# Second block of x in four chunks, decay logits later, quarter chunks on SP's queue

## The chip, the cores and the metric

One Trainium2 chip, a program on all 8 of its cores, every core with its own engines (PE or TensorE for matmuls, DVE, ACT, POOL, and SP, which only issues transfers) and its own 16 DMA engines. The cores don't exchange data. The time of an execution is that of the slowest core, in microseconds (us).

## The reference, cut to what matters

One layer of a hybrid sequence model on 2048 latent tokens and 256 context tokens, width 1024: an adaptive RMSNorm, one input projection, retention and mLSTM in both directions, an output projection, a gated MLP. What the change touches are the first steps:

```python
mod = (jax.nn.silu(cond) @ w_ada + b_ada)      # 6 vectors of 1024: sh1, sc1, g1, sh2, sc2, g2
h = rms_norm(x, norm1_g) * (1 + sc1) + sh1
proj = h @ w_in                                # keys, values, gates of both head groups
log_gamma = jax.nn.log_sigmoid(ret_decay_logit)
log_f = jax.nn.log_sigmoid(gates[:, 1])        # forget gates of the mLSTM
```

All is float32; a product is computed as three products of rounded parts (high and low).

## The kernel before, in words

Each of seven cores owns 294 latent tokens, the eighth the context. A core first folds all tokens that it does not own into states (`other_tokens`, until about 463 us), then projects its own tokens, attends, and runs output projection and MLP. The change touches `other_tokens` alone.

**Passes.** The 14 tiles of 128 other tokens are taken in 7 passes of two tiles (`PAIRS`, p = 0 to 6). A pass needs a block of x of 8 x 260 columns, normalised: ACT squares it in two halves (`square`, L412), DVE sums each half (`sum_tiles`, L674) and joins them (L677), PE sums over partitions (`sum_squares`, L564), DVE averages (`average`, L681), POOL takes the power (L925), PE spreads the result (`spread_norms`, L78), DVE multiplies (`normalise`, L686), ACT applies scale and shift (`modulate`, L426) and rounds (`round_h`, L435), DVE takes the low part (`split`, L692). The normalisation of block p+1 is done during pass p: its sum_squares stands on PE behind the product of ("rv", 1), its spread_norms behind ("mk", 1).

**Jobs of a pass on PE, in order:** gate, rk 0, rv 0, rk 1, rv 1, mk 0 to 3, mv 0, mv 1, and two transposes T. Five banks hold the results. The gate rows go through a small tile `gtmp` (ACT, L504), four small transfers on ACT's queue into `grows` (L509), three activations with two table loads (`soften`, L458 to L462), and three DVE operations (`gate_rows`, L722 to L726). In the last pass a scan over all rows follows (L733). All of this stands, on DVE, ahead of `rotate(1)`, the weighing of rv 1 (L815) and `average`.

**The start.** The first two sixths of the modulation, sh1 and sc1, come in 8 slots of 1 MB (`load_modulation(k)`, three slots in memory, so slot k waits for DVE's sums of slot k-3, `sum_modulation`, L757). The weights come in 8 pieces of 1 MB (`load_piece(i)`; pieces 0 to 3 are chunks for the first five jobs). Pass 0 computes these five jobs chunk by chunk (`stream`): chunk c needs slots 2c and 2c+1, piece c rounded by ACT (L417) and split by DVE (L775), and x modulated, rounded and split. After chunk 0, ACT computes log sigmoid of 8 decay logits (L475 to L479), waiting for six small constants; DVE waits for it ahead of slot 2. After chunk 1, ACT computes 16 small exponentials (L485, L486). The whole block 1 of x is loaded once all of block 0 has been split (`load_x(1)`), and is squared and summed after the streamed jobs.

**The later modulation.** The other four sixths come as 96 quarter chunks of 128 KB (`load_quarters`, two buffers, L448), issued from ACT's queue between its operations; each waits until DVE has summed the quarter two before it (`sum_quarters`, L712). An engine that issues a transfer runs its instructions in order, so a wait ahead of an issue holds all behind it.

**SP's queue** has everything else: the start in a fixed order (L353 to L376), then in each pass load_x(p+1), the values' stores (L390), tables of the next pass (L320 to L327) and the keys' stores (L399).

Of the kernel before, what the change touches and what calls it, by code (L numbers as in the profile page):

```python
# [24 lines left out]
P = 128  # L25
# [150 lines left out]
def other_tokens(nc, a, s, keep, out):  # L176
# [19 lines left out]
    with ExitStack() as ctx:  # L196
# [38 lines left out]
        gtmp = ssum[0:NG, 0:2 * P]  # L235
# [8 lines left out]
        rowmask = stage[:, 1, 3 * W + 2 * P:4 * W]  # L244
        rkpre, rk = stage[:, 2, 0:W], stage[:, 2, W:2 * W]
# [9 lines left out]
        first_loaded, wg_loaded = m.sem("first_loaded"), m.sem("wg_loaded")  # L255
# [47 lines left out]
        def width(g):  # L303
            return columns(g).stop - columns(g).start

        @block.sync
        def _(sp):
# [7 lines left out]

            def load_tables(p):
# [55 lines left out]
            load_piece(5)  # L372
            load_x(1)
# [32 lines left out]
        def _(act):  # L406
            def square(g):
                at = columns(g)
                act.wait_ge(x_loaded, 16 * (min(g, PAIRS) + 1))
                for c in range(2):  # L410
                    act.wait_ge(ssum_ready, 2 * g + c)
                    act.activation(sq[:, :, 0:width(g)], x[:, c * KT // 2:(c + 1) * KT // 2, at], ACT.Square).then_inc(squared, 1)  # L412
# [29 lines left out]
            def load_quarters(i):  # L442

                for q in range(2 * i, min(2 * i + 2, QUARTERS)):
                    c, part = divmod(q, D // QUARTER)
                    if q >= 2:
                        act.wait_ge(quarter_sum, q - 1)
                    act.dma_start(ada[:, q % 2, :], a["w_ada"][2 * KT + c, :, part * QUARTER:(part + 1) * QUARTER]  # L448
                                  ).then_inc(ada_loaded[q % 2], 16)

# [20 lines left out]
            def decays(c):  # L471

                if c == 0:
                    act.wait_ge(const_loaded, 16 * 6)
# [5 lines left out]
                if c == 1:  # L480
# [14 lines left out]
            split_weights(5)  # L495
            for p in range(PAIRS):
# [6 lines left out]
                act.wait_ge(ssq_ready, p + 1)  # L503
                act.activation(gtmp.rearrange("p (t n) -> p t n", t=2), src, ACT.Identity, bias=gbias[0:NG, 0:1]).then_inc(act_read, 1)  # L504
                act.wait_ge(*read_of(p, "gate"))
                act.wait_ge(grows_zeroed, 1)
                for g in range(4):
                    at = slice(g // 2 + 2 * p * P, g // 2 + 2 * (p + 1) * P)
                    act.dma_start(grows[32 * g:32 * g + HEADS, at], gtmp[g * HEADS:(g + 1) * HEADS, :]).then_inc(rows_loaded, 16)  # L509
                if p == 0:  # L510
                    load_quarters(0)
                for t in range(2):
# [15 lines left out]
                load_quarters(POINTS * p + 2)  # L528
                load_quarters(POINTS * p + 3)
                modulate(p + 1)  # L530
                load_quarters(POINTS * p + 4)
# [4 lines left out]
                load_quarters(POINTS * p + 5)  # L536
# [5 lines left out]
                load_quarters(POINTS * p + 6)  # L542
# [12 lines left out]
                load_quarters(POINTS * p + 7)  # L555
# [110 lines left out]
        def _(dve):  # L666
            def sum_tiles(g):
                dve.wait_ge(ssq_ready, g)
                dve.wait_ge(xn_ready, g)
                if 0 < g < GROUPS - 1:  # L670
                    dve.wait_ge(rows_loaded, 64 * g)
                for c, dst in enumerate((ssum, half)):
                    dve.wait_ge(squared, 2 * g + c + 1)
                    dve.tensor_reduce(dst[:, 0:width(g)], sq[:, :, 0:width(g)].rearrange("p k n -> p n k"), AX_X, ALU.add  # L674
                                      ).then_inc(ssum_ready, 1)
                dve.wait_ge(ssum_ready, 2 * g + 2)
                dve.tensor_tensor(ssum[:, 0:width(g)], ssum[:, 0:width(g)], half[:, 0:width(g)], ALU.add).then_inc(halves, 1)  # L677

# [103 lines left out]
            for c in range(CHUNKS):  # L782
                if c:
                    sum_modulation(2 * c)
                    sum_modulation(2 * c + 1)
# [3 lines left out]
                if c == 0:  # L789
                    dve.wait_ge(lg_act, 3)  # L790
                    dve.tensor_scalar(keep["lg"][:, :], logit[:, :], 0.0, None, ALU.min).then_inc(lg_dve, 1)
                    dve.wait_ge(lg_dve, 1)
                    dve.tensor_tensor(keep["lg"][:, :], keep["lg"][:, :], lgabs[:, :], ALU.subtract).then_inc(lg_dve, 1)
# [9 lines left out]
            split_weights(5)  # L803
            for p in range(PAIRS):
# [48 lines left out]
                sum_tiles(p + 1)  # L853
# [1523 lines left out]
```

## Time and profile before

| | us |
|---|---|
| median of the runs (3: 1064.06 to 1065.75) | 1064.14 |
| profiled execution, its own time | 1062.43 |
| span of its slowest cores (1 and 3) | 1060.3 |
| spans of the other cores | 1040.5 to 1055.1 |
| PE busy in the span (core 3) | 917.9 (87%) |
| DVE, ACT, POOL busy | 571.0, 368.6, 97.0 |

The table is from the page of core 3. The page's slices of PE are low in three places of the first 500 us: the first four slices (the start, to about 106 us), one slice at about 120 us, and slices from 424 us on (end of `other_tokens` and the change to the next stage). Between them PE is at 9 tenths at full granted clock. An engine's idle time counts only where PE, or whatever ends the stage, waits for it.

### The profile page before, as it was taken

How to read it: one execution, taken by the hardware profiler on the slowest of the kernel's cores; microseconds unless marked ns; L12 is line 12 of the kernel's file. 1: busy time of each engine (PE TensorE's matmuls, PEld its weight loads, DVE VectorE, ACT ScalarE, POOL GpSimd, SP SyncE). 2: the span in 40 equal slices, each digit the busy share in tenths (PEclk: the TensorE clock that was granted, in tenths of full speed). 3: DMA queues.
4: the chain of work that ended last, by engine and by line, in shares of the span. 5: the costliest groups of instructions: out<-in, count | busy, mean ns of one | idle time of the engine just before them, and what ended most of it. 6: DMA issues, size and time to landing. Idle time of an engine off the chain costs nothing. (4 is left out here: it accounts for less than half of the span.)

```text
span 1060.3 us, 13897 instructions; the slowest of 8 cores (1040.5 to 1060.3 us)
## 1 busy us (share of the span) xinstructions
PE 917.9 (87%) x5494; PEld 821.6 (77%) x5494; DVE 571.0 (54%) x1074; ACT 368.6 (35%) x588; POOL 97.0 (9%) x51
## 2 busy tenths in 40 slices
PE   1565899999999999848898695999979899999995
PEld 1455788888888888738888693467869899999995
DVE  4567556565656556646367763332244666774342
ACT  2542424242424242245413213431023465543330
POOL 1000000000000000006533410200000000000000
PEclk9896899999999999959989886786659899999997
DMA  8682313232323231165435623000016367554431
GB/s 259 182 313 74 107 52 89 78 91 75 85 82 100 66 100 62 46 195 174 138 101 159 179 81 130 1 1 1 1 68 225 107 221 250 160 170 159 158 102 45
DMA packets 72496, 124.21 MB, mean 117 GB/s; under 512 B 8048, under 2 KB 49776, under 8 KB 71792
## 3 DMA queue, kind: packets, MB, share of 16 engines
q1 hardware_dynamic: 54096, 102.68, 30.6%
q10 hardware_dynamic: 18336, 20.66, 6.9%
q8 instruction: 43, 0.70, 0.3%
q14 instruction: 21, 0.17, 0.1%
HBM read 113.03 MB, written 10.15 MB: 116 GB/s over the span
## 5 line engine op out<-in xcount | busy, mean ns | idle before, releaser
L124 PE MATMUL oth_acc<-oth_w,oth_hT 128*128 128x512 f32 x336 | 134.5, 400 | 0.0
L123 PE MATMUL oth_acc<-oth_w,oth_hT 128*128 128x512 f32 x336 | 134.4, 400 | 0.0
L125 PE MATMUL oth_acc<-oth_w,oth_hT 128*128 128x512 f32 x336 | 134.4, 400 | 0.0
L123 PE MATMUL mlp_acc<-mlp_yT,mlp_w 128*128 128x294 f32 x320 | 99.0, 310 | 6.7 <-DVE mlp_yT L2137 4.8
L125 PE MATMUL mlp_acc<-mlp_yT,mlp_w 128*128 128x294 f32 x320 | 97.5, 305 | 0.0
L124 PE MATMUL mlp_acc<-mlp_yT,mlp_w 128*128 128x294 f32 x320 | 97.4, 304 | 0.0
L1383 POOL TENSOR_TENSOR own_w<-own_raw,own_w 128x2048 fp32r<-128x2048 f32 x15 | 68.7, 4584 | 91.9 <-ACT own_w L1115 91.9
L123 PE MATMUL mlp_acc<-mlp_fT,mlp_w 128*128 128x294 f32 x256 | 77.0, 301 | 0.0
L124 PE MATMUL mlp_acc<-mlp_fT,mlp_w 128*128 128x294 f32 x256 | 76.3, 298 | 0.0
L125 PEld LDWEIGHTS oth_acc<-oth_w,oth_hT 128*128 128x128 f32 x336 | 64.4, 192 | 15.2
L125 PE MATMUL mlp_acc<-mlp_fT,mlp_w 128*128 128x294 f32 x256 | 76.1, 297 | 0.0
L123 PEld LDWEIGHTS oth_acc<-oth_w,oth_hT 128*128 128x128 f32 x336 | 64.9, 193 | 14.3
L124 PEld LDWEIGHTS oth_acc<-oth_w,oth_hT 128*128 128x128 f32 x336 | 64.3, 191 | 14.2
L123 PEld LDWEIGHTS mlp_acc<-mlp_yT,mlp_w 128*128 128x128 f32 x320 | 62.3, 195 | 7.6 <-DVE mlp_w L2097 4.9
L426 ACT ACTIVATE x<-x,mod,gain 128x260 f32<-128x260 f32 (+1 forms) x72 | 35.5, 572 | 93.5 <-DVE x L686 89.9
L2097 DVE TENSOR_TENSOR mlp_w<-first_raw,mlp_w 128x1024 fp32r<-128x1024 f32 x36 | 44.1, 1225 | 39.9 <-ACT mlp_w L2003 39.9
L123 PE MATMUL oth_acc<-oth_hT,oth_w 128*128 128x260 f32 x224 | 65.3, 291 | 0.0
L124 PE MATMUL oth_acc<-oth_hT,oth_w 128*128 128x260 f32 x224 | 64.1, 286 | 0.0
L125 PE MATMUL oth_acc<-oth_hT,oth_w 128*128 128x260 f32 x224 | 63.9, 285 | 0.0
L2097 DVE TENSOR_TENSOR mlp_w<-mlp_raw,mlp_w 128x1024 fp32r<-128x1024 f32 x36 | 44.1, 1225 | 36.6 <-ACT mlp_w L2003 34.3
L124 PEld LDWEIGHTS mlp_acc<-mlp_yT,mlp_w 128*128 128x128 f32 x320 | 62.7, 196 | 0.0
L123 PE MATMUL own_acc<-own_hT,own_w 128*128 128x296 f32 x192 | 62.6, 326 | 0.0
(300 smaller groups left out, 2110.0 us busy)
## 6 DMA issues: line engine op xcount, KB each, us to landing
own_raw<-in_w_in SPq DMA_DIRECT2D x16, 1024.0 KB, 6.4
first_raw<-in_w_ff SPq DMA_DIRECT2D x32, 512.0 KB, 4.0
mlp_raw<-in_w_ff SPq DMA_DIRECT2D x32, 512.0 KB, 3.8
oth_ada<-in_w_ada ACTq DMA_DIRECT2D x96, 128.0 KB, 2.2
oth_stage<-in_w_ada SPq DMA_DIRECT2D x8, 1024.0 KB, 12.8
x<-in_x_other SPq DMA_DIRECT2D x7, 1040.0 KB, 8.1
oth_w_raw<-in_w_in SPq DMA_DIRECT2D x8, 512.0 KB, 11.2
oth_w_raw<-in_w_in SPq DMA_DIRECT2D x4, 1024.0 KB
```

What stands on the lines that cost most here:

```text
L123: pe.matmul(acc, left(1, k), right(0, k), start=(first and k == 0), stop=False)
L124: pe.matmul(acc, left(0, k), right(1, k), start=False, stop=False)
L125: last = pe.matmul(acc, left(0, k), right(0, k), start=False, stop=(final and k == n - 1))
L426: last = act.activation(x[:, k, columns(g)], x[:, k, columns(g)], ACT.Identity, scale=keep["gain1"][:, k:k + 1], bias=keep["mod"][:, k:k + 1])
L1383: pool.tensor_tensor(w[:, j, 1, :, :], raw[:, n % 2, :, :], w[:, j, 0, :, :].bitcast(F32), ALU.subtract).then_inc(w_lo, 1)
L2097: dve.tensor_tensor(w[:, n % RING, 1, :, :], raw_of(n), w[:, n % RING, 0, :, :].bitcast(F32), ALU.subtract).then_inc(w_lo, 1)
```

## The change

- Block 1 of x is loaded in four chunks of 260 KB (`load_second`), each as soon as the same chunk of block 0 is split. ACT squares its first half in the middle of the start (ahead of the 16 exponentials), its second half behind the rounding of piece 5; DVE sums the halves around `wdec` and the splits of pieces 4 and 5. In the pass loop the squares and sums are then left out for p = 0.
- The decay logits have a semaphore of their own. Their three activations move behind chunk 1, DVE's two operations on them between slots 4 and 5, the 16 exponentials behind chunk 2 and behind the first half of the squares. The other constants move behind slot 3.
- Pieces 1 to 4 and the slots from 3 on change places in SP's order.
- The 96 quarter loads move from ACT's queue to SP's. `load_quarters(7p+7)` stands ahead of the keys' stores and so ahead of the next load_x.
- `gtmp` no longer shares memory with the sums. The four transfers of the gate rows move on ACT from straight behind L504 to behind the take of rk 0 and, for p from 1 on, behind both halves of `square(p+1)`; `soften(p)` follows them directly.

```diff
+            def load_second(c):
+                sp.wait_ge(h_lo, c + 1)
+                k = slice(c * CK, (c + 1) * CK)
+                sp.dma_start(x[:, k, 0:PW], a["x_other"][1, :, k, :]).then_inc(half_loaded[c // 2], 16)
...
-            load_constants(const_loaded, (logit, "logit"), (gbias, "gate_bias"))
+            load_constants(logit_loaded, (logit, "logit"))
+            load_piece(1)
             load_modulation(3)
-            load_piece(1)
-            load_constants(const_loaded, (dist, "dist"), (dmask, "dmask"), (count, "count"), (keep["tdir"], "tile_dir"))
+            load_constants(const_loaded, (gbias, "gate_bias"), (dist, "dist"), (dmask, "dmask"), (count, "count"),
+                           (keep["tdir"], "tile_dir"))
             load_modulation(4)
+            load_piece(2)
             load_modulation(5)
-            load_piece(2)
+            load_second(0)
             load_modulation(6)
+            load_piece(3)
             load_modulation(7)
-            load_piece(3)
+            load_second(1)
+            load_piece(4)
+            load_second(2)
             sp.dma_start(rope[:, :, :, :], a["rope_other"][0]).then_inc(rope_loaded, 16)
-            load_piece(4)
             load_piece(5)
-            load_x(1)
+            load_second(3)
...
                 if p == 0:
                     load_tables(0)
+                    load_quarters(0)
+                for i in range(1, 6):
+                    load_quarters(POINTS * p + i)
...
+                    if t == 0:
+                        load_quarters(POINTS * p + 6)
                     if t == 0 and p + 1 < PAIRS:
                         load_tables(p + 1)
...
+                load_quarters(POINTS * p + 7)
                 for t in range(2):
                     sp.wait_ge(*read_of(p, ("T", t)))
                     sp.dma_start(s["kml"][2 * p + t], kml[t]).then_inc(k_stored, 16)
...
-                if c == 0:
-                    act.wait_ge(const_loaded, 16 * 6)
+                if c == 1:
+                    act.wait_ge(logit_loaded, 16)
...
-                if c == 1:
+                if c == 2:
+                    square(1, (0,))
+                    act.wait_ge(const_loaded, 16 * 5)
                     act.wait_ge(lg_dve, 2)
...
                     if t == 0:
-                        square(p + 1)
-                        load_quarters(POINTS * p + 1)
+                        if p:
+                            square(p + 1)
+                        act.wait_ge(*read_of(p, "gate"))
+                        act.wait_ge(grows_zeroed, 1)
+                        for g in range(4):
+                            at = slice(g // 2 + 2 * p * P, g // 2 + 2 * (p + 1) * P)
+                            act.dma_start(grows[32 * g:32 * g + HEADS, at], gtmp[g * HEADS:(g + 1) * HEADS, :]).then_inc(rows_loaded, 16)
...
+            sum_half(1, 0)
             dve.wait_ge(lg_act, 3 + 8)
...
             split_weights(4)
             split_weights(5)
+            sum_half(1, 1)
+            join_halves(1)
```

## Rows read from the trace of the kernel before

**Rows 1.** Windows, core 3: stretch, length, busy us (instructions), PEclk, DMA share, GB/s.
```profile
0.00:32.00 32.00, 4.42 (x17) 4.19 (x18) 15.73 (x19) 8.42 (x9) 4.36 (x9) 1.00 0.89 263
36.00:44.00 8.00, 3.29 (x16) 2.32 (x14) 4.72 (x9) 4.95 (x6) 0.00 (x0) 0.89 0.01 5
44.00:68.00 24.00, 16.89 (x60) 13.24 (x60) 18.62 (x30) 14.23 (x29) 0.00 (x0) 0.75 0.95 311
60.00:64.00 4.00, 4.00 (x15) 3.20 (x14) 3.80 (x10) 0.54 (x1) 0.00 (x0) 0.67 1.00 353
130.00:430.00 300.00, 293.71 (x1681) 256.38 (x1681) 172.64 (x407) 97.81 (x150) 5.65 (x6) 0.99 0.29 81
```

**Rows 2.** Timeline of PE: start, us, instruction [idle before <-releaser].
```profile
47.45 0.58 PE L123 MATMUL oth_acc<-oth_hT,wg 128*128 128x260 f32 x1 [8.16 <-DVE oth_hT L692]
58.95 0.39 PE L123 MATMUL oth_acc<-oth_hT,wg 128*128 128x260 f32 x1 [2.72 <-DVE oth_hT L692]
68.37 0.39 PE L123 MATMUL oth_acc<-oth_hT,wg 128*128 128x260 f32 x1 [1.32 <-DVE oth_hT L692]
91.35 1.44 PE L564 MATMUL oth_norm<-ones,oth_ssum 128*128 128x1 f32 x6 [16.39 <-DVE oth_ssum L677]
101.75 0.83 PE L78 MATMUL oth_norm<-ident,oth_mean 128*128 128x128 f32 x6 [0.32 <-POOL oth_mean L925]
126.13 0.56 PE L123 MATMUL oth_acc<-oth_hT,wg 128*128 128x260 f32 x1 [4.83 <-DVE oth_hT L692]
```

**Rows 3.** Timelines of ACT and DVE at the start.
```profile
35.96 0.21 ACT L475 ACTIVATE oth_lgabs<-oth_logit 128x8 f32<-128x8 f32 x1 [6.90 <-DMA tdir<-in_tile_dir]
39.24 0.17 DVE L791 TENSOR_SCALAR lg<-oth_logit 128x8 f32<-128x8 f32 x1 [8.90 <-ACT oth_lgabs L479]
63.47 1.92 ACT L417 ACTIVATE oth_w<-oth_w_raw 128x2048 fp32r<-128x2048 f32 x1 [5.86 <-DMA oth_w_raw<-in_w_in]
83.22 0.42 DVE L712 SCALAR_TENSOR_TENSOR oth_ada<-oth_ada,oth_cond 128x256 f32<-128x256 f32 x1 [2.24 <-DMA oth_ada<-in_w_ada]
```

**Rows 4.** Groups of DVE by form, 0 to 130 us: count, busy, mean ns.
```profile
L757 DVE SCALAR_TENSOR_TENSOR oth_stage<-oth_stage,oth_cond 128x1024 f32<-128x1024 f32 x16 | 18.7, 1220 | 0.0
```

**Rows 5.** Windows of the exponentials, and of DVE's work up to pass 0's averaging.
```profile
46.41:50.87 4.46, 3.42 (x10) 2.84 (x11) 4.46 (x9) 4.45 (x17) 0.00 (x0) 0.50 1.03 257
68.24:100.49 32.25, 15.73 (x86) 14.29 (x87) 22.49 (x43) 9.77 (x9) 0.00 (x0) 0.74 0.44 148
```

**Rows 6.** Timeline of ACT, first activation of soften in pass 0.
```profile
119.96 0.41 ACT L458 ACTIVATE oth_stage<-grows 64x256 f32<-64x256 f32 x1 [2.11 <-DVE oth_ada L712]
```

**Rows 7.** Timelines of ACT (ACTq issues), DVE and PE in pass 2.
```profile
185.45 2.45 ACTq L509 DMA_DIRECT2D grows<-oth_ssum  x4
199.60 0.42 ACT L458 ACTIVATE oth_stage<-grows 64x256 f32<-64x256 f32 x1
208.00 0.43 DVE L834 TENSOR_TENSOR oth_stage<-oth_stage 128x256 f32<-128x256 f32 x1 [1.63 <-PE oth_st L581]
209.27 0.15 DVE L681 TENSOR_SCALAR oth_mean<-oth_norm 128x3 f32<-128x3 f32 x1
213.48 0.73 PE L78 MATMUL oth_norm<-ident,oth_mean 128*128 128x128 f32 x6
```

**Rows 8.** Timelines of ACT, PE and DVE in pass 6.
```profile
409.43 0.42 ACT L458 ACTIVATE oth_stage<-grows 64x256 f32<-64x256 f32 x1 [0.22 <-issue]
427.08 0.62 PE L78 MATMUL oth_norm<-ident,oth_mean 128*128 128x128 f32 x4 [2.87 <-POOL oth_mean L925]
450.95 0.43 DVE L712 SCALAR_TENSOR_TENSOR oth_ada<-oth_ada,oth_cond 128x256 f32<-128x256 f32 x1 [0.76 <-DMA oth_ada<-in_w_ada]
453.76 1.04 PE L78 MATMUL oth_norm<-ident,oth_mean 128*128 128x128 f32 x4 [4.56 <-POOL oth_mean L925]
```

**Rows 9.** DMA issues, 0 to 150 us: count, KB each, median us to landing.
```profile
oth_ada<-in_w_ada ACTq DMA_DIRECT2D x19, 128.0 KB, 2.2
mlstm_keys<-oth_stage SPq DMA_DIRECT2D x2, 256.0 KB, 4.5
```

More of the change, by code:

```diff
@@ L234, in other_tokens @@
         grows = keep["grows"]
-        gtmp = ssum[0:NG, 0:2 * P]
         raw = stage[:, 0, 0:HEADS * PW]
@@ L244, in other_tokens @@
         rowmask = stage[:, 1, 3 * W + 2 * P:4 * W]
+        gtmp = rowtmp[0:NG, :]
         rkpre, rk = stage[:, 2, 0:W], stage[:, 2, W:2 * W]
@@ L254, in other_tokens @@
         cond_loaded, sig0_ready, cond_ready = m.sem("cond_loaded"), m.sem("sig0_ready"), m.sem("cond_ready")
-        first_loaded, wg_loaded = m.sem("first_loaded"), m.sem("wg_loaded")
+        first_loaded, wg_loaded, logit_loaded = m.sem("first_loaded"), m.sem("wg_loaded"), m.sem("logit_loaded")
+        half_loaded = [m.sem(f"half_loaded{i}") for i in range(2)]
         w_loaded = [m.sem(f"w_loaded{i}") for i in range(PIECES)]
@@ L314, in load_x, with load_quarters @@
                     sp.dma_start(x[:, :, :], a["x_own"]).then_inc(x_loaded, 16)
+            def load_second(c):
+                sp.wait_ge(h_lo, c + 1)
+                k = slice(c * CK, (c + 1) * CK)
+                sp.dma_start(x[:, k, 0:PW], a["x_other"][1, :, k, :]).then_inc(half_loaded[c // 2], 16)
+            def load_quarters(i):
+                for q in range(2 * i, min(2 * i + 2, QUARTERS)):
+                    c, part = divmod(q, D // QUARTER)
+                    if q >= 2:
+                        sp.wait_ge(quarter_sum, q - 1)
+                    sp.dma_start(ada[:, q % 2, :], a["w_ada"][2 * KT + c, :, part * QUARTER:(part + 1) * QUARTER]
+                                  ).then_inc(ada_loaded[q % 2], 16)
             def load_tables(p):
@@ L406, in _, with square @@
         def _(act):
-            def square(g):
+            def square(g, halves_=(0, 1)):
                 at = columns(g)
-                act.wait_ge(x_loaded, 16 * (min(g, PAIRS) + 1))
-                for c in range(2):
+                for c in halves_:
+                    if g == 1:
+                        act.wait_ge(half_loaded[c], 32)
+                    else:
+                        act.wait_ge(x_loaded, 16 * max(min(g, PAIRS), 1))
                     act.wait_ge(ssum_ready, 2 * g + c)
@@ L440, in round_h @@
                     round_chunk(p, c)
[L442 to L449, printed above, removed]
             def soften(p):
@@ L495, in _ @@
             split_weights(5)
+            square(1, (1,))
             for p in range(PAIRS):
@@ L502, in _ @@
                 src = take("gate")[0:NG, 0:PW].rearrange("p (t n) -> p t n", t=2)[:, :, 1:P + 1]
-                act.wait_ge(ssq_ready, p + 1)
+                if p == 0:
+                    act.wait_ge(ada_sum, 2 * KT)
+                act.wait_ge(rows_loaded, 64 * p)
                 act.activation(gtmp.rearrange("p (t n) -> p t n", t=2), src, ACT.Identity, bias=gbias[0:NG, 0:1]).then_inc(act_read, 1)
[L505 to L511, printed above, removed]
                 for t in range(2):
@@ L527, in _ @@
                             soften(p)
-                load_quarters(POINTS * p + 2)
-                load_quarters(POINTS * p + 3)
                 modulate(p + 1)
-                load_quarters(POINTS * p + 4)
                 if p == PAIRS - 1:
@@ L535, in _ @@
                 act.activation(sig, conv, ACT.Sigmoid).then_inc(sig_ready, 1)
-                load_quarters(POINTS * p + 5)
                 src = take(("mv", 0))
@@ L541, in _ @@
                 act.activation(mv_aug[:, :, 0:HD], src.rearrange("p (h e) -> p h e", h=HEADS), ACT.Copy).then_inc(act_read, 1)
-                load_quarters(POINTS * p + 6)
                 if p == 0:
@@ L554, in _ @@
                     act.activation(kml[t], src, ACT.Copy).then_inc(act_read, 1)
-                load_quarters(POINTS * p + 7)
             modulate(GROUPS - 1)
@@ L666, in _, with sum_half, join_halves, sum_tiles @@
         def _(dve):
-            def sum_tiles(g):
+            def sum_half(g, c):
                 dve.wait_ge(ssq_ready, g)
                 dve.wait_ge(xn_ready, g)
[L670 to L675, printed above, removed]
+                dve.wait_ge(squared, 2 * g + c + 1)
+                dve.tensor_reduce((ssum, half)[c][:, 0:width(g)], sq[:, :, 0:width(g)].rearrange("p k n -> p n k"), AX_X, ALU.add
+                                  ).then_inc(ssum_ready, 1)
+            def join_halves(g):
                 dve.wait_ge(ssum_ready, 2 * g + 2)
                 dve.tensor_tensor(ssum[:, 0:width(g)], ssum[:, 0:width(g)], half[:, 0:width(g)], ALU.add).then_inc(halves, 1)
+            def sum_tiles(g):
+                sum_half(g, 0)
+                sum_half(g, 1)
+                join_halves(g)
             def average(g):
@@ L784, in _ @@
                     sum_modulation(2 * c)
+                if c == 2:
+                    dve.wait_ge(lg_act, 3)
+                    dve.tensor_scalar(keep["lg"][:, :], logit[:, :], 0.0, None, ALU.min).then_inc(lg_dve, 1)
+                    dve.wait_ge(lg_dve, 1)
+                    dve.tensor_tensor(keep["lg"][:, :], keep["lg"][:, :], lgabs[:, :], ALU.subtract).then_inc(lg_dve, 1)
+                if c:
                     sum_modulation(2 * c + 1)
@@ L788, in _ @@
                 split_chunk(0, c)
[L789 to L793, printed above, removed]
+            sum_half(1, 0)
             dve.wait_ge(lg_act, 3 + 8)
@@ L852, in _ @@
                     dve.wait_ge(scaled, 2 * HEADS)
-                sum_tiles(p + 1)
+                if p:
+                    sum_tiles(p + 1)
                 sum_quarters(POINTS * p + 1)
```

## The prediction

> **What bounds the kernel now.** I read the spans of the cores first (1 and 3 end last, both at 1060.3 us), then windows of core 3. From 130 to 430 us PE is busy 293.7 of 300 us at a granted clock of 0.99 [rows 1]: nothing done for other engines helps there, and only a new stall counts. So I looked at where PE waits in this stage. It waits 8.16, 2.72 and 1.32 us ahead of chunks 1 to 3, 16.39 us for the summed squares of block 1 of x, 4.83 us between pass 0 and pass 1 [rows 2], and in pass 6 2.87 us and 4.56 us for the two averages [rows 8]. The reader is to see that the long waits of the start are chains through ACT, DVE and the queue. The transfers themselves stop: 5 GB/s between 36 and 44 us [rows 1]. That is the logits' doing. ACT waits 6.90 us for the last small constant, DVE then 8.90 us for ACT [rows 3]; slot 5 may be loaded only when DVE has summed slot 2, and slot 2 stands behind the logits.
>
> **The start.** The wait goes, so slot 2 is summed right behind chunk 0, at about 30.3 us (two sums of 1.22 us each [rows 4]), slot 3 at about 33. Slots 5, 6 and 7 are then issued by about 33, 36 and 41 us, while the queue still holds megabytes: it no longer runs dry. Up to and with slot 7 the new order has 14.7 MB (x, 8 slots, 4 pieces, the condition, small ones, a 260 KB chunk of the second x). By 32 us 32 x 263 GB/s = 8.4 MB are in [rows 1]. The other 6.3 MB take 24 us at those 263 GB/s and 18 us at 353, the best window; the busy stretch of 44 to 68 us had 311 [rows 1]. I take 300, near that: 21 us, slot 7 at 53.0 us (49.8 to 55.9).
>
> What is late next is ACT. It now squares the first half of block 1 ahead of the exponentials, and this needs the chunk that lands behind slot 7: 53.0 + 0.26 MB/300 GB/s = 53.9. Queued behind that wait on ACT are the square (1.1 us, L412), the exponentials with their table load (4.46 us [rows 5]) and then all of chunk 3. That gives 53.9 + 1.1 + 4.5 = 59.5 us for ACT's rounding of piece 3. In the kernel before that rounding started at 63.47 [rows 3] and PE's chunk 3 at 68.37 [rows 2], 4.9 us later, on the chain of ACT and DVE alone. So chunk 3 starts at 64.4 us: of the 8 us of dry queue only 4.0 reach it. Chunks 1 and 2 come some 9 us earlier, which is hidden; PE idles ahead of chunk 3 instead, about 7 us, so I let chunk 3 begin at half clock: 8.8 us as chunk 1 took (47.45 to 58.95 less 2.72) for the 6.6 of before (68.37 to 91.35 less 16.39) [rows 2]. It ends at 73.2, before DVE is ready.
>
> **Squares of block 1.** From chunk 3's split to the average of pass 0 DVE worked 22.49 of 32.25 us [rows 5]. The work stays, the two halves and the join included; the waits go, because the squares are there, and because rk 0 is no longer taken behind issues of gate rows and quarters. A little stays: the first quarter waited for its transfer until 83.22 [rows 3], and it, with all of SP's loads behind the last chunk (3.5 MB, about 10 us at 353), lands at about 77, when DVE wants it. With 0.8 us for this and the next quarter's landing, the average comes at 64.3 + 22.5 + 0.8 = 87.6. Before it came at 100.49, and PE spread it at 101.75 [rows 2], 1.3 later. So 88.9 now: **12.9 us earlier**. PE's 16.39 us wait shrinks to about 1 us, but PE gets ahead of the DVE and waits 3 to 4 us at this spreading, where before it waited 0.32. That can put the clock at its lower level (1.2 of 2.4 GHz) for the next jobs; after 8.16 us of idleness such a start cost 8.8 - 6.6 = 2.2 us. I take half, **-1.1** (0 to -2.2).
>
> **Quarters off ACT's queue.** In pass 0 soften began at 119.96 after a wait of 2.11 us for the DVE's sum of a quarter, ahead of an issue [rows 6]. It is on the chain soften, gate rows, split, PE at 126.13 [rows 2]. Without it **+2.1** (at most the 4.83 of PE's wait, at least 0.5, as PE ends its transposes at 121.3 in any case). In the passes after it PE does not wait for ACT and the edit is worth nothing. At the end one quarter came 0.76 us late [rows 8], ahead of the last average, for which PE waits 4.56 [rows 8]: **+0.8**. The 96 issues, two waits of SP per point, come ahead of SP's keys' stores and load_x; these go out some 1.5 us later in each pass. Behind them wait rk 0 of the next pass and its squares, and DVE takes the squares 4 us after ACT has them; I take nothing.
>
> **Gate rows behind the squares.** This speaks against the change. For p from 1 on the four transfers leave ACT only after both squares, and soften stands right behind. Before, they left at 185.45 and had 14 us; soften started at 199.60, the moment the squares were done [rows 7]. Now the last of four issues (2.45 us for four [rows 7]) starts 1.9 us after the squares and lands some time later. No row shows its landing. The nearest by size are the quarters, 2.2 us, the farthest the keys' stores of 256 KB, 4.5 us [rows 9]; below, 1 us is possible, as these stay in SBUF. I take 2.2. Soften is then 4.1 us late. In passes 1 to 5 DVE's chain has slack: it loses its wait of 1.63 us, the average moves from 209.27 to 211.8, PE could spread at 213.1 and wants to at 213.48 [rows 7]. So 0.4 us are left and the five passes cost nothing, but only just. In pass 6 there is no slack: the scan stands in the chain and PE waits already 2.87 us at 427.08 [rows 8]. There soften began at 409.43, with an issue and 0.2 us ahead of it [rows 8]; it now begins at 413.3: **-3.9**, with **-0.3** for a longer low clock.
>
> **Sum.** 12.9 - 1.1 + 2.1 + 0.8 - 3.9 - 0.3 = 10.5 us. The profiled execution took 1062.4, its span 1060.3, and would come to 1051.9; it lies 1.7 below the median of 1064.1. From the median: **1053.6 us**. Later stages start earlier and are the same.
>
> **Rivals.** (1) The memory gives more once the queue never dries. For it: 353 GB/s in a window while all cores load [rows 1]; against it: the first 32 us, also never dry, had 263. Slot 7 then lands at 49.8, 3.2 us earlier, and all of the start with it: 1050.4. The Trainium skill, "DMA: Bandwidth & Descriptors", section "Specifications", puts HBM's limit per core at about 358 GB/s; an estimate by that figure is 49.6 us for slot 7 and a time of 1050.2. This trace's best window of 4 us agrees with such a ceiling, its longer ones stay under it.
>
> (2) SP becomes the late queue: load_quarters(7p+7) waits for DVE's last sum of a pass, and the keys' stores and x behind it. If this delays PE by 1 us in each of five passes the time is 1058.6. Against it: the slack of about 4 us above.
>
> (3) The other side, slower or no gain: the gate rows land late. Each us of landing beyond 2.65 is paid in passes 1 to 5 as well as in pass 6. At 4.5 us it costs 2.3 more in pass 6 and 5 x 1.85 in the others, 11.6 in all: 1065.2, slower than before. It decides from a landing of 4.4 us on. For it: x and the keys' stores use the same 16 engines; against: at that time of a pass they are done.
>
> (4) The start gains less: at 263 GB/s slot 7 comes at 55.9, and the time is 1056.5; ACT's wait for the second x is the mechanism that would show. It is the slow end of my forecast, not another mechanism.
>
> **How the numbers follow.** A measurement tells about 0.2% (2.1 us) from no change. Forecast with its own range 1051.5 to 1056.5: 0.52. Rival 1: 0.14. Rival 2, 1057 to 1061: 0.14. Rival 3: 0.13, of which half within 0.2% or slower by less than a gain, 1061 to 1064, and half beyond. A larger gain than all (below 1049): 0.04; something that I don't see, on either side: 0.03. Range 1048.5 to 1061. Faster by over 0.2%: 0.86; within: 0.08; slower: 0.06.
>
> **What would show it.** Right: no window without transfers between 36 and 44 us; ACT's first square of block 1 waits for the x chunk at about 54, PE's chunk 3 starts at about 64; PE's L564 has a wait of 1 to 2 us in place of 16.39, L78 in pass 0 stands at about 89 behind POOL; pass 1's gate on PE at about 113; soften in pass 2 some 4 us behind the second square, PE without a wait at L78; in pass 6 a wait of 6 to 7 us at L78. Wrong: chunk 3 at 60 or at 68 us (rate, or the order on ACT); a wait at L78 in passes 1 to 5; more than 1 us of wait at the gate of each pass; a lower clock in passes 1 to 5 than 0.99.

## Result and the profile after

The changed kernel took 1060.21 us in the median of 20 runs, the kernel before, run beside it, 1064.10. The ratio is 0.9953, with a 95% interval of 0.9932 to 0.9973. (The ratios here leave out executions in which one half of the chip ran at a lower clock than the other; a median over all executions can lie above what its ratio says, and where too few are left no ratio is given.) That is a gain of 5.0 us (2.9 to 7.2), where 10.5 were forecast and 1053.6 us was the predicted time. It became faster, by a little less than half of what I expected.

The rows below are those of core 3, as before, and it is not the slowest core this time: core 2 ended at 1063.5 us, core 3 at 1054.5 (1060.3 before). Both began the next stage at the same time (458.6 and 458.2 us); core 2 took 604.9 us from there, core 3 596.3. So the time of the slowest core scatters by more than the start decides.

Windows of the changed kernel, core 3: stretch, length, busy us (instructions) of PE, PE's weight loads, DVE, ACT and POOL, granted clock, share of the DMA engines, GB/s.

```profile
0.00:32.00 32.00, 4.20 (x17) 3.99 (x18) 17.09 (x22) 10.27 (x10) 4.37 (x9) 1.00 0.90 272
36.00:44.00 8.00, 8.00 (x38) 6.54 (x38) 5.02 (x9) 6.19 (x9) 0.00 (x0) 1.00 1.00 299
44.00:68.00 24.00, 11.63 (x45) 8.99 (x44) 14.53 (x21) 13.20 (x27) 0.00 (x0) 0.77 0.62 211
60.00:68.00 8.00, 1.19 (x4) 1.15 (x5) 4.15 (x3) 7.97 (x17) 0.00 (x0) 0.53 0.06 18
92.00:96.00 4.00, 3.09 (x15) 3.10 (x15) 2.78 (x7) 0.00 (x0) 0.85 (x1) 0.50 0.21 70
96.00:100.00 4.00, 4.00 (x28) 4.00 (x27) 1.40 (x5) 3.26 (x7) 0.00 (x0) 0.74 0.20 66
130.00:430.00 300.00, 290.92 (x1681) 255.06 (x1680) 170.87 (x407) 100.17 (x157) 5.66 (x6) 0.99 0.27 78
```

The dry stretch from 36 to 44 us (5 GB/s in [rows 1]) is full: 299 GB/s. But another has appeared from 60 to 68 us, with 18 GB/s. SP's queue stands there at the last chunk of the second x, which waits for the split of chunk 3, and with it wait the state, two pieces of weights, the tables and the first quarters.

Timeline of PE of the changed kernel, core 3: start, us, instruction [idle before <-releaser].

```profile
49.51 0.39 PE L123 MATMUL oth_acc<-oth_hT,wg 128*128 128x260 f32 x1 [3.18 <-DVE oth_hT L713]
66.81 0.58 PE L123 MATMUL oth_acc<-oth_hT,wg 128*128 128x260 f32 x1 [9.19 <-DVE oth_hT L713]
76.13 0.83 PE L581 MATMUL oth_norm<-ones,oth_ssum 128*128 128x1 f32 x6 [0.97 <-DVE oth_ssum L693]
92.91 1.44 PE L78 MATMUL oth_norm<-ident,oth_mean 128*128 128x128 f32 x6 [4.55 <-POOL oth_mean L951]
117.63 0.36 PE L123 MATMUL oth_acc<-oth_hT,wg 128*128 128x260 f32 x1 [2.75 <-DVE oth_hT L713]
204.37 0.73 PE L78 MATMUL oth_norm<-ident,oth_mean 128*128 128x128 f32 x6
420.76 1.04 PE L78 MATMUL oth_norm<-ident,oth_mean 128*128 128x128 f32 x4 [5.65 <-POOL oth_mean L951]
447.28 1.04 PE L78 MATMUL oth_norm<-ident,oth_mean 128*128 128x128 f32 x4 [3.53 <-POOL oth_mean L951]
```

Line by line against [rows 2, 8]: chunk 2 begins 9.4 us earlier, chunk 3 only 1.6 (66.81 for 68.37). The 16.39 us for the summed squares are 0.97, but a wait of 4.55 us stands at the spreading. Pass 1's gate comes 8.5 us earlier (117.63 for 126.13). In pass 6 the wait at L78 (the spreading) has grown from 2.87 to 5.65.

Timelines of ACT and DVE of the changed kernel, core 3: the start, pass 0, and pass 2.

```profile
53.95 1.23 DVE L778 SCALAR_TENSOR_TENSOR oth_stage<-oth_stage,oth_cond 128x1024 f32<-128x1024 f32 x1 [2.21 <-DMA oth_stage<-in_w_ada]
56.47 1.07 ACT L441 ACTIVATE oth_sq<-x 128x1040 f32<-128x1040 f32 x1 [8.03 <-DMA x<-in_x_other]
57.57 1.28 ACT L507 ACT_TABLE_LOAD   x1
58.86 0.31 ACT L507 ACTIVATE oth_vw<-oth_vw,lg 128x14 f32<-128x14 f32 x1
61.93 1.89 ACT L446 ACTIVATE oth_w<-oth_w_raw 128x2048 fp32r<-128x2048 f32 x1
63.85 2.29 DVE L796 TENSOR_TENSOR oth_w<-oth_w_raw,oth_w 128x2048 fp32r<-128x2048 f32 x1 [7.13 <-ACT oth_w L446]
81.12 0.43 DVE L733 SCALAR_TENSOR_TENSOR oth_ada<-oth_ada,oth_cond 128x256 f32<-128x256 f32 x1 [2.31 <-DMA oth_ada<-in_w_ada]
83.78 0.43 DVE L733 SCALAR_TENSOR_TENSOR oth_ada<-oth_ada,oth_cond 128x256 f32<-128x256 f32 x1 [0.21 <-DMA oth_ada<-in_w_ada]
87.25 4.48 DVE L796 TENSOR_TENSOR oth_w<-oth_w_raw,oth_w 128x2048 fp32r<-128x2048 f32 x2
91.65 0.15 DVE L702 TENSOR_SCALAR oth_mean<-oth_norm 128x3 f32<-128x3 f32 x1
189.46 1.07 ACT L441 ACTIVATE oth_sq<-x 128x1040 f32<-128x1040 f32 x1 [3.33 <-DVE oth_ssum L688]
189.54 2.43 ACTq L544 DMA_DIRECT2D grows<-oth_stage  x4
193.09 0.41 ACT L478 ACTIVATE oth_stage<-grows 64x256 f32<-64x256 f32 x1 [2.56 <-DMA grows<-oth_stage]
201.17 0.15 DVE L702 TENSOR_SCALAR oth_mean<-oth_norm 128x3 f32<-128x3 f32 x1
```

The start is to be read from the second line: ACT stands still for 8.03 us in front of the square. Behind that square it has the exponentials and chunk 3, and DVE then waits 7.13 us for ACT. Slot 7 itself was summed from 53.95 on.

The cores of one execution differ by 4 to 10 us in when they begin the next stage, so the experiments are read by means over the eight cores, each of one profiled execution. I read them from the timelines of PE of all cores; times are us from the start of the span, and the number in brackets is PE's wait there.

| | chunk 3 | spreading, pass 0 (wait) | gate, pass 1 (wait) | wait at L78, pass 6 | next stage |
|---|---|---|---|---|---|
| before | 65.5 | 99.2 (0.1) | 123.7 (4.95) | 2.87 | 461.9 |
| changed | 66.7 | 93.0 (5.3) | 117.3 (2.74) | 5.68 | 457.5 |
| gate rows early | 67.3 | 93.9 (5.0) | 118.6 (2.74) | 2.73 | 455.5 |
| square late | 61.6 | 88.3 (5.3) | 112.8 (2.75) | 5.68 | 452.8 |
| quarters on ACT | 66.9 | 93.8 (5.5) | 121.4 (5.92) | 6.54 | 464.1 |
| logits alone | 59.3 | 94.3 (0.3) | 119.3 (5.42) | 2.87 | 457.0 |
| quarters first | 67.5 | 92.9 (4.3) | 117.5 (2.74) | 5.68 | 458.0 |
| splits late | 67.4 | 89.4 (0.8) | 112.8 (3.66) | 5.68 | 453.7 |
| x before slot 7 | 63.9 | 90.7 (5.7) | 115.5 (2.74) | 5.68 | 454.8 |
| four edits | 61.4 | 82.8 (0.2) | 106.2 (3.90) | 2.73 | 443.2 |
| quarters alone | 66.0 | 101.3 (0.3) | 123.6 (2.75) | 2.67 | 460.1 |
| last chunk later | 66.8 | 90.9 (2.7) | 115.2 (2.74) | 5.68 | 455.7 |
| five edits | 61.4 | 89.4 (0.0) | 112.7 (3.81) | 2.73 | 449.6 |

### The profile page after: what moved, and what is told of

The parts are those of the page before. It is cut to its first block and busy times, and to the rows that moved or that the text cites. A ratio compares the mean times of both kernels' runs of the same rounds, so it can differ in the third digit from the quotient of the medians.

```text
span 1063.5 us, 13913 instructions; the slowest of 8 cores (1039.7 to 1063.5 us)
## 1 busy us (share of the span) xinstructions
PE 924.5 (87%) x5494; PEld 827.6 (78%) x5494; DVE 563.2 (53%) x1074; ACT 368.2 (35%) x588; POOL 96.9 (9%) x51
## 5 line engine op out<-in xcount | busy, mean ns | idle before, releaser
L123 PE MATMUL mlp_acc<-mlp_yT,mlp_w 128*128 128x294 f32 x320 | 99.2, 310 | 7.0 <-DVE mlp_yT L2163 4.8
L125 PEld LDWEIGHTS oth_acc<-oth_w,oth_hT 128*128 128x128 f32 x336 | 64.4, 192 | 15.2
## 6 DMA issues: line engine op xcount, KB each, us to landing
oth_stage<-in_w_ada SPq DMA_DIRECT2D x8, 1024.0 KB, 12.9
```

The source lines that it names most:

```text
L123: pe.matmul(acc, left(1, k), right(0, k), start=(first and k == 0), stop=False)
L125: last = pe.matmul(acc, left(0, k), right(0, k), start=False, stop=(final and k == n - 1))
```

## Experiments

My theory after the comparison: the logits' part did what it should, and most of its gain was spent again by four links of the same chain that the change itself put there or left there: the early square on ACT, the first quarters' landing, the pause at the spreading with the lower clock behind it, and the late gate rows of pass 6. The rival: the start is bound by the transfers' rate or by PE, and no reordering brings more. The ratios are to the kernel before, run beside each experiment.

**Gate rows early.** The transfers of the gate rows go back ahead of the squares; all else is as changed.

```diff
                     if t == 0:
-                        if p:
-                            square(p + 1)
                         act.wait_ge(*read_of(p, "gate"))
...
+                        if p:
+                            square(p + 1)
```

> The changed kernel with one part undone: in passes 1 to 6 the four transfers of the gate rows leave ACT ahead of the squares, as before the change. My theory: their late route costs only pass 6, where PE's wait ahead of the spreading grew from 2.87 to 5.65 us. That wait falls back to about 2.9 us, passes 1 to 5 stay at 52.7 us from gate to gate, the own stage starts 2.8 us earlier than in the changed kernel (mean over the cores 457.5), and the time falls by about 2.8 us. Rival: the wait of pass 6 has grown because SP loads x_own later, so it stays at 5.6 us and nothing moves.

Measured: 1054.61 us, 0.9901 (0.9866 to 0.9936). Timelines of ACT and PE of this kernel, core 3, pass 6:

```profile
402.01 0.42 ACT L478 ACTIVATE oth_stage<-grows 64x256 f32<-64x256 f32 x1
419.66 0.62 PE L78 MATMUL oth_norm<-ident,oth_mean 128*128 128x128 f32 x4 [2.73 <-POOL oth_mean L951]
```

Soften has no wait in front of it, and PE's wait is back at 2.73. From pass 1's gate to this spreading the mean core takes 300.2 us, 303.0 in the changed kernel: 2.8 us, all of it the wait (5.68 to 2.73). The mechanism of my third term is shown, and the passes 1 to 5 didn't pay. From there to the next average PE takes 25.8 us in place of 26.3 with the same wait before that one: 0.5 us more. The clock gives them: behind this spreading it stands at the lower level for 3.4 us here, as in the kernel before, and for 4.5 us in the mean of the changed kernel. The time moved by more than the trace explains, but the two intervals touch.

**Square late.** ACT's first square of block 1 moves behind chunk 3.

```diff
                 if c == 2:
-                    square(1, (0,))
...
             modulate(0, after_chunk)
+            square(1, (0,))
             split_weights(4)
```

> The changed kernel with the first half of block 1's squares moved on ACT from behind chunk 2 to behind chunk 3 (the exponentials stay behind chunk 2). My theory: what holds chunk 3 is ACT's wait of 8.03 us for the second chunk of x, with the exponentials and piece 3 queued behind it; slot 7 is in at 54. Chunk 3 then starts at about 59.5 us instead of 66.8, the spreading in pass 0 at about 86.5 instead of 92.9, the own stage some 6 us earlier, and the time falls by 5 to 6 us. Rival: the transfers hold the start (slot 7 and pieces 4 to 7), and DVE only waits for them instead: spreading within 1.5 us of 92.9, the time within 1 us.

Measured: 1053.17 us, 0.9910 (0.9876 to 0.9944). Timelines of ACT, DVE and PE, core 3:

```profile
49.29 1.28 ACT L506 ACT_TABLE_LOAD   x1
56.13 1.23 DVE L778 SCALAR_TENSOR_TENSOR oth_stage<-oth_stage,oth_cond 128x1024 f32<-128x1024 f32 x1 [3.57 <-DMA oth_stage<-in_w_ada]
58.94 1.11 ACT L455 ACTIVATE x<-x,mod,gain 128x260 f32<-128x260 f32 x2 [3.36 <-DVE gain L790]
61.77 0.58 PE L123 MATMUL oth_acc<-oth_hT,wg 128*128 128x260 f32 x1 [3.33 <-DVE oth_hT L713]
```

The exponentials now run at 49.29, while slot 7 is still coming, and chunk 3 begins 5.6 us behind the start of slot 7's sum, 12.9 in the changed kernel (66.81 - 53.95). In the mean chunk 3 comes 5.1 us earlier, pass 1's gate 4.5 and the next stage 4.8. The order on ACT, not the rate, held the start. Chunk 3 comes 2 us later than the 59.5 that I expected, and on all eight cores it stands 5.6 us behind the start of slot 7's sum: slot 7 is what binds next.

**X before slot 7.** SP issues the second chunk of block 1 ahead of slot 7 instead of behind it.

> The changed kernel with the second chunk of block 1 issued ahead of modulation slot 7 instead of behind it. Theory: ACT's square of the first half waits for this chunk, which landed 2.5 us behind slot 7; ahead of the slot it lands 2 to 3 us earlier, ACT squares at about 54 us instead of 56.5, chunk 3 begins 2 us earlier (64.7 us in the mean of the cores instead of 66.7), time -2 us. Rival: what comes late is not the transfer's place but the 1 MB slot itself: ACT's modulation of chunk 3 then waits for slot 7, and chunk 3 is less than 0.7 us earlier.

Measured: 1057.23 us, 0.9916 (0.9884 to 0.9947). Timelines of ACT, DVE and PE, core 3:

```profile
55.32 1.08 ACT L441 ACTIVATE oth_sq<-x 128x1040 f32<-128x1040 f32 x1 [4.73 <-DMA x<-in_x_other]
58.71 1.23 DVE L778 SCALAR_TENSOR_TENSOR oth_stage<-oth_stage,oth_cond 128x1024 f32<-128x1024 f32 x1 [4.83 <-DMA oth_stage<-in_w_ada]
65.66 0.58 PE L123 MATMUL oth_acc<-oth_hT,wg 128*128 128x260 f32 x1 [5.90 <-DVE oth_hT L713]
```

The square comes 1.2 us earlier here and 3.4 us ahead of slot 7's sum; in the mean both the square and chunk 3 come 2.8 us earlier. So the chunk's late landing is the price, as the theory says. Slot 7 pays 4.8 us on this core, without being the bound; on cores 1 and 5 chunk 3 stands 5.7 us behind its sum, so there it is about to be one.

**Quarters on ACT.** The 96 loads go back to ACT's queue, at their old places between its operations; the gate rows stay late, now with the loads 7p+1 ahead of them.

> The changed kernel with the 96 quarter loads back on ACT's queue, at their places of before. My theory: pass 0 gets back the 2.1 us ahead of soften, PE's wait ahead of pass 1's gate grows from 2.75 to about 4.8 us, and the time rises by 2 us; passes 1 to 5 stay at 52.7 us. Rival: the quarters cost ACT's queue nothing that PE waits for, or SP's longer queue costs as much: own stage within 0.7 us of the changed kernel's.

Measured: 1064.38 us, 0.9989 (0.9960 to 1.0018). The wait at pass 1's gate is 5.92 us in the mean instead of 2.74: 3.2 us, where I expected 2. The issues now stand in front of soften, which explains it but isn't shown apart. Another 1.7 us lie in the passes 1 to 5, which I expected unchanged, and 0.9 us in the wait at L78 of pass 6. The next stage begins 6.6 us later. That is more than this part is worth alone, so I tried it alone:

**Quarters alone.** The kernel before with only its quarter loads on SP's queue.

> The kernel before with one part of the change alone: all quarter chunks issued from SP's queue. The prediction gave this part 2.1 us at the gate of pass 1 and 0.8 us at the end of the stage. In the changed kernel, taking this part back cost 4.1 us at that gate, but there the quarters' issues also stood ahead of the late gate rows. Theory: alone on the kernel before it is worth 2 to 3.5 us: pass 1's gate waits 2 to 3 us in place of 4.95, the stage ends 2 to 3.5 us earlier, time -2 to -3. Rival: the two parts need each other; with the gate rows early, ACT's queue of issues was hidden, PE's wait at the gate stays above 4 us and the time changes by less than 1 us.

Measured: 1064.41 us beside 1068.66 of the kernel before in the same job, 0.9955 (0.9930 to 0.9980). Timeline of PE, core 3:

```profile
92.87 1.44 PE L561 MATMUL oth_norm<-ones,oth_ssum 128*128 128x1 f32 x6 [17.65 <-DVE oth_ssum L674]
125.59 0.56 PE L123 MATMUL oth_acc<-oth_hT,wg 128*128 128x260 f32 x1 [2.75 <-DVE oth_hT L689]
```

The gate's wait falls from 4.95 to 2.75 us, the last average's from 3.96 to 3.54. Together 2.6 us. The next stage starts 1.8 earlier although the spreading of pass 0 came 2.1 later in this execution; from that spreading on it is 3.9 us. Another 1.3 us lie in pass 1: from its gate to that of pass 2 the mean core takes 55.1 us before, 53.8 here and 54.0 in the changed kernel, and from there to the gate of pass 6 all three take 210.8 to 210.9. What shortens pass 1 stands in the next section. The theory is right at the gate; the rival, that both parts need each other, falls there. The time moved by 4.8 us (2.1 to 7.5), more than the 2 to 3 I expected.

**Logits alone.** The kernel before with only the logits' semaphore, the later activations, DVE's two operations ahead of slot 5, and the exponentials behind chunk 2. SP's order is as before.

> The kernel before with the logits' part alone: their own semaphore, log sigmoid behind chunk 1, exponentials behind chunk 2, DVE's operations between slots 4 and 5; SP's order, block 1's squares, quarters and gate rows as before. My theory: the dry queue between 36 and 44 us is the logits' doing, and nothing now stands on ACT between chunk 2 and chunk 3 but 4.5 us of exponentials; chunk 3 starts at 58 to 60 us, the spreading of pass 0 follows 33.4 us later as before, at about 92, and the own stage starts at about 455, 2 us ahead of the whole change; the time is 6 to 8 us below the kernel before. Rival: without x in chunks the head is no better than before, since block 1 is loaded after chunk 3 in any case: spreading at 97 or later and a time within 3 us of before.

Measured: 1061.95 us, 0.9970 (0.9936 to 1.0004). Timeline of PE, core 3:

```profile
57.00 0.59 PE L123 MATMUL oth_acc<-oth_hT,wg 128*128 128x260 f32 x1 [3.43 <-DVE oth_hT L694]
80.50 1.44 PE L566 MATMUL oth_norm<-ones,oth_ssum 128*128 128x1 f32 x6 [14.27 <-DVE oth_ssum L679]
115.27 0.56 PE L123 MATMUL oth_acc<-oth_hT,wg 128*128 128x260 f32 x1 [4.81 <-DVE oth_hT L694]
```

This is the run that says most. Chunk 3 begins at 59.3 us in the mean (core 3, at 57.00, is the earliest), 6.1 earlier than before and 7.3 earlier than with the whole change: most of the 8 dry us can reach it. And the next stage begins at 457.0, no later than with the whole change (457.5). At the stage's end, in these two profiles, the other parts add up to nothing. The time itself gained less than the 6 to 8 us expected, and its interval includes no gain. That interval is of the slowest core. The eight cores' spans, averaged over all the executions that the ratio uses, are 1047.5 us here and 1053.7 for the kernel before, 6.3 us less, and 1048.7 for the changed kernel in its own job. So the logits alone do gain; whether the whole change is 1 or 2 us better or worse than they are stays open.

**Quarters first.** The first two quarters ahead of pieces 6 and 7.

```diff
+            load_quarters(0)
             load_piece(6)
             load_piece(7)
```

> The changed kernel with its first two quarter chunks issued ahead of pieces 6 and 7 of the weights instead of behind them and the tables. Theory: in the changed kernel DVE waits 2.31 us at about 81 us for the first quarter, because it lands behind 2 MB of weights that were themselves held until chunk 3 was split. That wait goes, the average and the spreading of pass 0 come 2.0 to 2.3 us earlier (spreading at about 91 us in the mean of the cores, 92.95 now), and the time falls by about 2 us against the changed kernel. Rival: the quarters of the next points or pieces 6 and 7 come late instead, and less than 1 us is gained.

Measured: 1061.16 us, 0.9956 (0.9936 to 0.9976). Timeline of DVE, core 3:

```profile
79.41 0.41 DVE L733 SCALAR_TENSOR_TENSOR oth_ada<-oth_ada,oth_cond 128x256 f32<-128x256 f32 x1
83.88 0.43 DVE L733 SCALAR_TENSOR_TENSOR oth_ada<-oth_ada,oth_cond 128x256 f32<-128x256 f32 x1 [2.13 <-DMA oth_ada<-in_w_ada]
```

The theory misses. The first pair is there, but the second pair, whose loads wait for the first pair's sums, is then awaited for 2.13 us instead of 0.21. Under 1 us is left, and no change in time can be seen.

**Last chunk later.** The last chunk of block 1 goes behind the state and pieces 6 and 7.

> The changed kernel with the last chunk of block 1 issued behind the state and pieces 6 and 7 of the weights instead of ahead of them. Its issue waits for the split of chunk 3, so in the changed kernel all loads behind it wait too and the queue runs dry from 60 to 68 us (29 and 7 GB/s). Theory: the dry stretch is filled, the first quarters land before DVE wants them, DVE's waits of 2.31 and 0.21 us go, and the spreading of pass 0 comes 2 us earlier, time -2. Rival: the last chunk itself comes late, ACT's second square and DVE's second sum wait for it by 1 us or more, and the spreading stays within 1 us of the changed kernel.

The profiled execution took 1057.23 us, and no ratio is given. The stretch from 60 to 68 us is full (333 and 309 GB/s in its halves), and DVE's two waits are 0.51 and 0.86 us. The spreading comes 2.1 us earlier in the mean, from the summed squares on 2.3 us. In the mean DVE waits 0.56 us for the first four quarters, 2.73 in the changed kernel: that wait came from the dry queue of 60 to 68 us.

**Splits late.** DVE splits pieces 6 and 7 behind the normalisation instead of ahead of the average.

```diff
-                if p == 0:
-                    split_weights(6)
-                    split_weights(7)
                 average(p + 1)
...
                 normalise(p + 1)
+                if p == 0:
+                    split_weights(6)
+                    split_weights(7)
```

> The changed kernel with DVE's splits of pieces 6 and 7 (4.48 us) moved from ahead of the average of block 1 to behind its normalisation. Theory: PE's 4.55 us wait at the spreading of pass 0 shrinks to below 0.5 us, the spreading comes at about 88.5 us, and with no pause the granted clock of the 8 us behind it stays at its higher level, which gives up to 2.4 us more. Pass 1's gate comes 4.5 to 6.5 us earlier, and the time falls by as much. Rival: DVE is the chain in any case, the splits only move, the last jobs of pass 0 wait for pieces 6 and 7 or the gate of pass 1 waits for DVE's splits of block 1: the wait at the gate grows from 2.75 to about 5 us and 2 us or less are gained.

Measured: 1058.85 us, 0.9927 (0.9902 to 0.9952). Windows and timeline of PE, core 3:

```profile
92.00:96.00 4.00, 4.00 (x34) 3.96 (x34) 4.00 (x3) 3.98 (x9) 0.00 (x0) 1.00 0.00 0
96.00:100.00 4.00, 4.00 (x19) 3.25 (x18) 4.00 (x16) 0.97 (x1) 0.00 (x0) 1.00 0.20 66
88.36 0.83 PE L78 MATMUL oth_norm<-ident,oth_mean 128*128 128x128 f32 x6 [0.79 <-POOL oth_mean L951]
111.60 0.56 PE L123 MATMUL oth_acc<-oth_hT,wg 128*128 128x260 f32 x1 [3.67 <-DVE oth_hT L713]
```

The granted clock in 92 to 96 us is 1.00, not 0.50: 2.4 GHz instead of 1.2, now that PE has no pause of 4.55 us ahead. From the spreading to the gate, less the wait there, core 3 takes 19.57 us (111.60 - 3.67 - 88.36); the changed kernel took 21.97 (117.63 - 2.75 - 92.91), the kernel before 19.55. So the lower clock cost 2.4 us on this core, and 1.9 in the mean (21.6 to 19.7). Of the gain, 1 us is given back as a longer wait at the gate, the rest arrives: the next stage begins 3.8 us earlier. By the ratios the time gained 2.8 us on the changed kernel, with intervals that overlap; I had expected 4.5 to 6.5.

**Four edits.** Gate rows early, square late, quarters first, splits late.

> The changed kernel with four edits together: the gate rows' transfers back ahead of the squares in passes 1 to 6, the first half of block 1 squared behind chunk 3, the first two quarters ahead of pieces 6 and 7, and DVE's splits of pieces 6 and 7 behind the normalisation. Theory: each is a link of its own in one chain and they add: 2.7 at the spreading of pass 6, 4.8 at chunk 3, 2.0 at the first quarters, 4.5 at the spreading of pass 0, together 14 us below the changed kernel, about 1045 us, 0.982 of the kernel before. Rival: the start is bound by what stands next (the weights' pieces, PE's own work), and the edits overlap: 1049 us or more.

Measured: 0.9801 (0.9773 to 0.9829), which is about 1044 us and rests on three executions; the profiled one took 1044.36. Timeline of PE, core 3:

```profile
61.68 0.57 PE L123 MATMUL oth_acc<-oth_hT,wg 128*128 128x260 f32 x1 [2.07 <-DVE oth_hT L713]
82.91 0.72 PE L78 MATMUL oth_norm<-ident,oth_mean 128*128 128x128 f32 x6
106.30 0.56 PE L123 MATMUL oth_acc<-oth_hT,wg 128*128 128x260 f32 x1 [3.93 <-DVE oth_hT L713]
406.46 1.04 PE L78 MATMUL oth_norm<-ident,oth_mean 128*128 128x128 f32 x4 [2.73 <-POOL oth_mean L951]
```

The links add. The next stage begins 14.3 us earlier than in the changed kernel. The single edits gave 4.8 (square late) and, counted from chunk 3, which itself scatters by up to 0.9 us, 2.7, 0.4 and 4.5: 12.4 in all. The other 2 us I can't place. This kernel beats both, by 15 us of the changed one's 1059 and 21 of the one before.

**Five edits.** The four, and the last chunk later.

> The kernel of four edits with a fifth, the last chunk of block 1 behind the state and pieces 6 and 7. Theory: as its DVE waits there for the quarters' second pair too, it gains 1 to 2 us over the four edits, ratio to the kernel before about 0.979. Rival: with chunk 3 starting at 61.4 us, the queue has no dry stretch long enough for 2.5 MB, the last chunk lands 1 to 3 us late and the ratio is 0.981 to 0.983.

Measured: 0.9885 (0.9849 to 0.9920). Timelines of ACT and PE, core 3:

```profile
73.44 1.07 ACT L441 ACTIVATE oth_sq<-x 128x1040 f32<-128x1040 f32 x1 [7.29 <-DMA x<-in_x_other]
77.08 1.44 PE L581 MATMUL oth_norm<-ones,oth_ssum 128*128 128x1 f32 x6 [8.13 <-DVE oth_ssum L693]
```

The rival's side, and worse than it said. With chunk 3 at 61.4 us the last chunk is on the path, and behind 2.75 MB (the state, two quarters, two pieces) it makes ACT wait 7.29 us. What helped the changed kernel costs this one 6.5 us at the spreading (82.8 to 89.4), and 0.8% of the time.

## Why the prediction was wrong

Its terms, on core 3, each with what the rows give:

| term | predicted | measured | from |
|---|---|---|---|
| start, to pass 0's spreading | +12.9 | +8.8 | 101.75 to 92.91 |
| lower clock behind it | -1.1 | -2.4 | 19.55 to 21.97 |
| quarters off ACT | +2.1 | +2.1 | gate's wait 4.83 to 2.75 |
| last quarter | +0.8 | +1.0 | last wait 4.56 to 3.53 |
| gate rows, pass 6 | -3.9 | -2.8 | wait 2.87 to 5.65 |
| lower clock behind that | -0.3 | -0.9 | L78 to L78 less its wait: 22.12 to 22.99 |
| passes 1 to 5 | 0 | +0.6 | gate to gate, 265.61 to 264.98 |
| sum | 10.5 | 6.4 | next stage 464.61 to 458.16: 6.45 |

The steps that failed are the start, the first term, by 4.1 us, and the lower clock behind it, by 1.3 us: the mechanism was right and the sizes were not. The measured 1060.2 us lies in my range, but in the band of 1057 to 1061 that I gave to rival 2, and what rival 2 describes did not happen; that the range holds it is luck.

- *Slot 7 at 53.0 us, from 6.3 MB at 300 GB/s.* Measured 53.95, and 54.7 in the mean of the cores. From 32 us on core 3 moved 315 GB/s, but 6.9 MB had come by then and not 6.3, so part of the loads behind slot 7 came ahead of its end; two errors nearly cancel. Rival 1, more from the memory, falls: it needed slot 7 at 49.8. By the limit of about 358 GB/s per core in the Trainium skill's "DMA: Bandwidth & Descriptors", section "Specifications", an estimate is 49.6. This trace stays under that figure: 302 to 328 GB/s on the eight cores from 32 to 54 us. The prediction took 353 GB/s for the best window of 4 us in the kernel before, and it isn't:

```profile
76.00:80.00 4.00, 0.00 (x0) 0.00 (x0) 1.81 (x6) 1.56 (x2) 0.00 (x0) 0.96 1.01 386
```

  In that window the cores 0, 2, 5 and 7 moved only 30 to 167 GB/s, each counted from its own start. So it does not show what a core gets while all of them load.
- *The chunk of x at 53.9, 0.9 us behind slot 7.* I priced it by size over rate. ACT had it at 56.47, 2.5 us behind the start of slot 7's sum. With slot 7's 0.95 this makes chunk 3 begin at 66.8 and not 64.4, 2.4 us late. In the mean of the cores slot 7 is 1.7 us late and the chunk, 1.6 us behind it, 0.7. From the rounding of piece 3 on the prediction's 4.9 us held (61.93 to 66.81).
- *0.8 us for the quarters' landing.* It was 2.5 (2.31 and 0.21), 1.7 us more. I let the 3.5 MB behind the last chunk take 10 us at 353 GB/s. SP issued the last chunk at 66.78, and the first quarter was summed at 81.12, 14.3 us later, at 240 GB/s:

```profile
66.78:81.12 14.34, 11.34 (x46) 9.54 (x47) 11.93 (x18) 8.05 (x8) 0.00 (x0) 0.74 0.83 240
```

  With the 2.4 above, this is the difference of 4.1 between 12.9 and 8.8.
- *Half of 2.2 us for the clock.* 2.4 us, and 2.1 in the mean of the cores (19.5 to 21.6). A pause of 4.55 us is shorter than the 8.16 of chunk 1, from which I took the price, and cost the whole of it.
- *Nothing in the passes 1 to 5.* They gained 0.6 us, all in pass 1, by a shorter stretch at the lower clock behind its gate. The 7 us from that gate on, before and changed:

```profile
126.00:133.00 7.00, 6.87 (x32) 6.59 (x33) 2.51 (x7) 1.99 (x5) 0.00 (x0) 0.65 0.78 218
117.60:124.60 7.00, 6.97 (x35) 6.56 (x36) 2.40 (x7) 1.88 (x4) 0.00 (x0) 0.76 0.55 172
```

  The granted clock is 0.65 after a wait of 4.83 us and 0.76 after one of 2.75; at two levels, 0.50 and 1.00, that is 4.9 us at the lower one and 3.4. The pass took 54.81 and 54.21 us. On core 2 of the changed kernel, where the clock stayed at 1.00 although the wait was the same 2.75, it took 52.69, as the passes behind it do; so what the low stretch costs is shown, and not what sets its length.

Of the rest, the quarters' part has its 2.1 us, shown alone. Gate rows: the mechanism is shown; in pass 2 soften began 2.6 us after the squares' end (190.53 to 193.09) and not 4.1, and the passes 1 to 5 had room: the average at 201.17, the spreading at 204.37 without a wait. Rivals 2 and 3 fall, as the gates of passes 1 to 6 stand no farther apart than before. Rival 4 named the right place, ACT's wait for the second x, but as the slow end of a rate; the experiments show it to be the order on ACT.

Two things besides. Core 3 of the kernel before was one of its late ones: there four cores had an early start (0, 2, 5 and 7, at pass 0's spreading by 96.0 to 98.0 us) and four a late one (100.7 to 102.0). The dry stretch from 36 to 44 us has 5 to 16 GB/s on the late cores and 134 to 161 on the early ones, so [rows 1] show it at its worst. The mean core gained 6.2 us at the spreading, not 8.8, and 4.3 at the next stage; the time of the slowest, 5.0. And I priced the early square on ACT but never set the change against one without it. The comparison that I didn't make is with the logits alone: chunk 3 at 59.3 us, the spreading at 94.3 and the next stage at 457.0. So 4.9 of the 6.2 us that the mean core gained at the spreading are the logits', and splitting block 1 gave most of its share back on ACT.

Open: why 260 KB land 2.5 us behind the slot ahead of them. SP issued the two at 40.66 and 41.08 us. Core 3 is the worst of the eight, whose mean is 1.6, and in the runs with gate rows early, quarters on ACT, quarters first and splits late the mean is 0.8 to 1.1. The trace doesn't split a transfer's wait in the queue from its own time.

## What to carry over

When a wait is removed, price the instruction that now stands first in line on the next engine, together with everything queued behind it: here a square of 1.1 us, put ahead of 4.5 us of exponentials and a chunk, cost 5 us. A load that waits for a late event belongs at the end of an in-order queue only as long as what it brings isn't itself on the path; the same move gained 2 us in one version and lost 6.5 in another. Time a part alone as well as the whole: here the logits alone, a small part of the edit, brought the next stage as early as all of it. And where cores scatter, take means over them and over the executions; one core in one profile was off by 2 us and more.

## What the runs showed of the chip

- A pause of PE of 4.55 us was followed by 4 us at a granted clock of 0.50 and 4 us at 0.74, and cost 2.4 us; without the pause the same stretch had 1.00.
- Four transfers of 4 KB from SBUF to SBUF: the fourth issue began at about 191.4 us (189.54 + 2.43 less one issue of 0.59) and ACT went on at 193.09, so it landed within 1.7 us; the prediction took 2.2.
- A table switch showed as 1.28 us: the load starts at 57.57 and the exponential at 58.86, the square before it had ended at 57.54. The Trainium skill, "ScalarE: Activation LUTs", section "What ACT_TABLE_LOAD costs", has another 1.38 us of draining on top, 2.66 in all; this trace shows none of it between these three instructions.
